# Spreading one row of factors by TensorE, reordering loads at the start, interleaving two kinds of weight blocks, and dividing the last scale

## The diff under test

The first norm's factors are no longer broadcast from DRAM to 128 partitions (1 MB landed) but loaded as one row of 8 KB; four matmuls with a row of constants spread them into PSUM, and VectorE copies them out. x comes in four pieces per half, and the first four weight units are issued between its halves. ScalarE's and VectorE's order of splits at the start is changed to match. Gate and grouped jobs alternate; the products of a grouped job go into the buffer of the gate, are split once per group, and the activation buffers a and b swap roles from there on. The last norm's factors are multiplied in before the row's factor is known, and ScalarE and VectorE then each scale two of the four pieces.

```diff
@@ sync
-            e.dma_start(resid[:, 0, :], x_in[:, 0, :]).then_inc(*x_ready[0].inc("x", by=16))
-            load_row(0, "mix_pre", t["mix_pre_gain"][0])
-            loads(1)
-            e.dma_start(resid[:, 1, :], x_in[:, 1, :]).then_inc(*x_ready[1].inc("x", by=16))
+            for c, cols in enumerate(PIECES):
+                e.dma_start(resid[:, 0, cols], x_in[:, 0, cols]).then_inc(*x_ready[c].inc("x", by=16))
+            loads(RAW_SLOTS - 1)
+            for c, cols in enumerate(PIECES):
+                e.dma_start(resid[:, 1, cols], x_in[:, 1, cols]).then_inc(
+                    *x_ready[len(PIECES) + c].inc("x", by=16))
...
-                for c, cols in enumerate(PIECES):
-                    e.wait_ge(*row_scaled.at(("final", half, c)))
+                for c in (2, 0, 3, 1):
+                    cols = PIECES[c]
+                    e.wait_ge(*(finished if c < 2 else row_scaled).at(("final", half, c)))
                     e.dma_start(out_v[:, half, cols], wide_rows[:, half, cols]).then_inc(*stored.inc("out", by=16))
@@ order of the jobs
+        gates_and_groups = [("gate", 0, pool_gate[0])]
+        for i in range(1, len(pool_gate)):
+            gates_and_groups += [("gate", i, pool_gate[i]), ("group", i - 1, group_jobs[i - 1])]
+        gates_and_groups.append(("group", len(group_jobs) - 1, group_jobs[-1]))
@@ tensor
+            e.wait_ge(*gain_ready.at("mix_pre"))
+            e.wait_ge(*consts_made.at("ones"))
+            for c, cols in enumerate(PIECES):
+                e.matmul(banks[:, c, :], mean_ones[0:1, :], rows[0][0:1, cols], start=True, stop=True).then_inc(
+                    *gain_spread.inc(c))
             e.wait_ge(*ident_ready.at("ident"))
             run_all(turned("mix", 0, 1))
@@ scalar
+            e.dma_start(rows[0][0:1, :], t["mix_pre_gain"]).then_inc(*gain_ready.inc("mix_pre", by=16))
...
             squares_of_x(0)
+            highs(1)
             for n, _ in enumerate(turned("mix", 0, "a", 1)):
-                if n > 0:
-                    high_of(n - 1)
-            for n in range(4, SPLIT_SLOTS):
-                high_of(n)
-
+                if n > 1:
+                    highs(n - 1)
+            highs(RAW_SLOTS)
             squares_of_x(1)
+            highs(SPLIT_SLOTS - 1)
             run_all(turned("mix", 1, "a", 0))
...
+            def final_norm(half):
+                e.wait_ge(*rstd_made.at(("final", half)))
+                for c in range(2):
+                    n = wide_rows[:, half, PIECES[c]]
+                    e.wait_ge(*product.at(("final", half, c)))
+                    e.activation(n, n, ACT.Copy, scale=rstd[:, half:half + 1]).then_inc(
+                        *finished.inc(("final", half, c)))
@@ vector
+            for c, cols in enumerate(PIECES):
+                e.wait_ge(*gain_spread.at(3))
+                e.tensor_scalar(rows[0][:, cols], banks[:, c, :], float(D_A), None, ALU.mult).then_inc(
+                    *gain_kept.inc(c))
             e.wait_ge(*squashed.at("table"))
             mean_squares("mix", 0, ("mix", 0, 3))
             scale_rows("mix", 0, 0, "mix_pre")
             for n, _ in enumerate(turned("mix", 0, "a", 1)):
                 if n > 0:
-                    low_of(n - 1)
-            for n in range(4, SPLIT_SLOTS):
-                low_of(n)
-
+                    lows(n - 1)
+            lows(SPLIT_SLOTS - 3)
             mean_squares("mix", 1, ("mix", 1, 3))
+            lows(SPLIT_SLOTS - 2)
             scale_rows("mix", 1, 0, "mix_pre")
+            lows(SPLIT_SLOTS - 1)
...
-            for i, job in enumerate(pool_gate):
+            for kind, i, job in gates_and_groups:
                 units_of(job)
                 gather(job)
+                if kind == "group":
+                    k = 2 * i
+                    y = silu_gate[:, k:k + 2, :]
+                    e.wait_ge(*gathered.at((job.id, 0)))
+                    e.wait_ge(*gate_scaled.at(k + 1))
+                    e.tensor_tensor(y, value_of(job), y, ALU.mult).then_inc(*product.inc(("grp", i)))
+                    value_free[job.pair] = (product, ("grp", i))
+                    if i % jobs_g == jobs_g - 1:
+                        g = i // jobs_g
+                        split(("grp", g), "b", slice(g * tiles_g, (g + 1) * tiles_g), BOTH,
+                              silu_gate[:, g * tiles_g:(g + 1) * tiles_g, :])
+                    continue
...
+            def take_gained(c, half):
+                cols = PIECES[c]
+                take_added(proj_b[c], c, half)
+                e.wait_ge(*taken.at((proj_b[c].id, half)))
+                e.tensor_tensor(wide_rows[:, half, cols], resid[:, half, cols], rows[0][:, cols], ALU.mult).then_inc(
+                    *product.inc(("final", half, c)))
+
             def final_norm(half):
...
-                for c, cols in enumerate(PIECES):
-                    e.scalar_tensor_tensor(n[:, cols], h[:, cols], rstd[:, half:half + 1], rows[0][:, cols],
-                                           ALU.mult, ALU.mult).then_inc(*row_scaled.inc(("final", half, c)))
-                yield
+                for c in (2, 3):
+                    n = wide_rows[:, half, PIECES[c]]
+                    e.wait_ge(*product.at(("final", half, c)))
+                    e.tensor_scalar(n, n, rstd[:, half:half + 1], None, ALU.mult).then_inc(
+                        *row_scaled.inc(("final", half, c)))
```

More of the change, by code:

```diff
@@ L181, in build @@
         ident_ready = signal("ident_ready")
-        x_ready = [signal(f"x_ready{i}") for i in range(HALVES)]
+        x_ready = [signal(f"x_ready{i}") for i in range(HALVES * len(PIECES))]
+        gain_ready = signal("gain_ready")
         row_ready = [signal(f"row_ready{i}") for i in range(2)]
@@ L188, in build @@
         unit_used = signal("unit_used")
+        gain_spread = signal("gain_spread")
         rows_turned = signal("rows_turned")
@@ L203, in build @@
         normed = signal("normed")
+        finished = signal("finished")
         squashed = signal("squashed")
@@ L216, in build @@
         consts_made = signal("consts_made")
+        gain_kept = signal("gain_kept")
         mean_square = signal("mean_square")
@@ L258, in build @@
         grp = [narrow_jobs(w_grp[g], tiles_g, 0, group_dim) for g in range(N_POOL)]
+        group_jobs = [j for g in grp for j in g]
+        gates_and_groups = [("gate", 0, pool_gate[0])]
+        for i in range(1, len(pool_gate)):
+            gates_and_groups += [("gate", i, pool_gate[i]), ("group", i - 1, group_jobs[i - 1])]
+        gates_and_groups.append(("group", len(group_jobs) - 1, group_jobs[-1]))
         proj_a = wide_jobs(w_out_a)
@@ L270, in build @@
             order += up[s] + down[s - 1]
-        order += down[-1] + pool_u + pool_gate + [j for g in grp for j in g] + proj_a
+        order += down[-1] + pool_u + [j for _, _, j in gates_and_groups] + proj_a
         order += vals + keys + [j for b in queries for j in b] + gates + proj_b
@@ L694, in tensor @@
                            lambda: run_all(turned("pool", 1, 0, before=("pool", 0))))
-            for job in pool_u[2:] + pool_gate:
+            for job in pool_u[2:]:
                 narrow(job, "a", by_four("pool"))
-            for g in range(N_POOL):
-                for job in grp[g]:
-                    narrow(job, "b", lambda k, h: ("pooled", k // tiles_g), g * tiles_g)
+            for kind, i, job in gates_and_groups:
+                if kind == "gate":
+                    narrow(job, "a", by_four("pool"))
+                else:
+                    narrow(job, "b", lambda k, h: ("pooled", k // tiles_g), i // jobs_g * tiles_g)
             def gated_comes(k, h):
-                return ("grp", k // tiles_g, (k % tiles_g) // 2)
+                return "grp", k // tiles_g
             for job in proj_a[:-1]:
-                wide(job, "a", gated_comes)
-            wide_by_half(proj_a[-1:], "a", gated_comes, 0, lambda: turned("keys", 0, 2, 1, ("pool", 1)))
+                wide(job, "b", gated_comes)
+            wide_by_half(proj_a[-1:], "b", gated_comes, 0, lambda: turned("keys", 0, 2, 1, ("pool", 1)))
             aside.finish()
@@ L710, in second_keys @@
                 yield
-            wide_by_half(vals[0:1], "b", by_four("keys"), 0, second_keys)
+            wide_by_half(vals[0:1], "a", by_four("keys"), 0, second_keys)
             aside.finish()
@@ L716, in tensor @@
             for job in vals[1:]:
-                wide(job, "b", by_four("keys"))
+                wide(job, "a", by_four("keys"))
             for job in keys:
-                narrow(job, "b", by_four("keys"))
+                narrow(job, "a", by_four("keys"))
             heads_done = 0
@@ L766, in tensor @@
                 for g, job in enumerate(queries[b]):
-                    narrow(job, "a", by_four("queries"))
+                    narrow(job, "b", by_four("queries"))
                     if g == 0 and b >= 2:
@@ L786, in tensor @@
             for job in proj_b[:-1]:
```

(95 more changed lines are left out.)

7 lines of the change are left out of this document (3 added, 4 removed).

## The computation

```python
u = rms_norm(h, mix_pre_gain)          # h is x, (256, 2048); the first norm
p = u @ w_in                           # first product
...                                    # convolutions, w_out, feed-forward
hdn = rmsnorm(x, norm_a)
proj = hdn @ w_in_a                    # 2048 x 4096
u, gate = proj[..., :2048], proj[..., 2048:]
pooled = multiscale_causal_pool(u)     # four groups of 512 features
y = einsum('bsgc,gcd->bsgd', pooled, w_grp_a).reshape(b, s, 2048) * scale_a
x = x + (y * silu(gate)) @ w_out_a
...                                    # keys, values, queries, attention
x = x + (merged * silu(gate)) @ w_out_b
return rmsnorm(x, norm_f)              # the last norm
```

## Where the time went without the edit

| | |
|---|---|
| median of 3 runs | 2087.19 us (2086.46 to 2089.46) |
| profiled execution, its own time | 2090.05 us |
| its span | 2088.2 us |
| mean granted TensorE clock | 0.995 |
| PE busy (share of the span) | 2039.8 us (98%) |
| PE weight loads | 1787.0 us (86%) |
| DVE busy | 1413.1 us (68%) |
| ACT busy | 1014.3 us (49%) |
| read from DRAM | 378.20 MB, 183 GB/s over the span |

### Its profile

One profiled execution on the slowest core, in us unless ns is written; L12 is line 12 of the kernel. 1 busy time (PEld: TensorE's weight loads), 2 busy tenths in 40 slices (PEclk: granted clock), 3 DMA queues, 4 the chain that ended last, 5 costly groups with the idle time before them and its releaser, 6 DMA issues.

```text
span 2088.2 us, 28640 instructions
## 1 busy us (share of the span) xinstructions
PE 2039.8 (98%) x11624; PEld 1787.0 (86%) x11624; DVE 1413.1 (68%) x1733; ACT 1014.3 (49%) x1352; POOL 8.0 (0%) x19
## 2 busy tenths in 40 slices
PE   6999999999999999999999998999999999999998
PEld 6999987988888888888879887887888888888886
DVE  5999856664655556555576756556577888888754
ACT  4666565444444444444445555445444455454542
POOL 0000000000000000000000000000000000000000
PEclk9999999999999999999999999999999999999999
DMA  6665646666566565666645565655566544545573
GB/s 217 196 186 164 191 135 232 212 199 201 190 187 196 187 195 189 188 196 189 194 147 162 170 215 161 222 189 193 184 197 188 160 156 147 181 147 160 173 260 109
DMA packets 305860, 384.28 MB, mean 184 GB/s; under 512 B 11673, under 2 KB 237209, under 8 KB 303936
## 3 DMA queue, kind: packets, MB, share of 16 engines
q1 hardware_dynamic: 305536, 382.22, 57.3%
q10 hardware_dynamic: 192, 0.23, 0.0%
HBM read 378.20 MB, written 4.19 MB: 183 GB/s over the span
## 4 chain that ended last, share of the span: by engine, by line
PE 92%; DVE 2%; issue 2%; DMA 2%; ACT 1%; SPq 0%; POOL 0%; DVEq 0%; POOLq 0%; ACTq 0%
PE job_banks L517 32%; PE job_banks L520 16%; PE job_banks L560 10%; PE job_banks L562 10%; PE job_banks L561 10%; PE job_banks L489 3%; PE job_banks L488 3%; PE job_banks L490 3%; PE aux_banks L740 1%; DMA raw_weights<-in_w_in 1%; ACT weights_high L803 1%; DVE weights_low L1185 1%; PE aux_banks L597 1%; PE aux_banks L562 0%; PE aux_banks L561 0%
## 5 line engine op out<-in xcount | busy, mean ns | idle before, releaser
L1185 DVE TENSOR_TENSOR weights_low<-raw_weights,weights_high 128x1024 fp32r<-128x1024 f32 x696 | 841.4, 1223 | 507.8 <-ACT weights_high L803 502.3
L803 ACT ACTIVATE weights_high<-raw_weights 128x1024 fp32r<-128x1024 f32 x696 | 727.6, 1056 | 623.5 <-PE job_banks L520 255.1
L517 PE MATMUL job_banks<-act_a,weights_high 128*128 128x512 f32 (+1 forms) x2816 | 854.7, 386 | 11.1 <-DVE weights_low L1185 6.4
L520 PEld LDWEIGHTS job_banks<-act_a,weights_low 128*128 128x128 f32 x2768 | 513.1, 190 | 108.1
L520 PE MATMUL job_banks<-act_a,weights_low 128*128 128x256 f32 (+1 forms) x2768 | 539.6, 277 | 0.0
L517 PEld LDWEIGHTS job_banks<-act_a,weights_high 128*128 128x128 f32 x2816 | 432.2, 191 | 13.6 <-DVE weights_low L1185 7.2
L560 PE MATMUL job_banks<-weights_high,act_b 128*128 128x512 f32 x864 | 337.5, 391 | 0.2 <-DVE act_b L1208 0.2
L562 PE MATMUL job_banks<-weights_high,act_b 128*128 128x512 f32 x864 | 336.4, 389 | 0.0
L561 PE MATMUL job_banks<-weights_low,act_b 128*128 128x512 f32 x864 | 336.4, 389 | 0.0
L562 PEld LDWEIGHTS job_banks<-weights_high,act_b 128*128 128x128 f32 x864 | 162.3, 188 | 33.8
L560 PEld LDWEIGHTS job_banks<-weights_high,act_b 128*128 128x128 f32 x864 | 162.5, 188 | 33.5 <-issue 0.4
(11 more groups left out here) (133 smaller groups left out, 1416.5 us busy)
## 6 DMA issues: line engine op xcount, KB each, us to landing
raw_weights<-in_w_up SPq DMA_DIRECT2D x128, 512.0 KB, 3.8
raw_weights<-in_w_down SPq DMA_DIRECT2D x128, 512.0 KB, 4.5
raw_weights<-in_w_in_b SPq DMA_DIRECT2D x128, 512.0 KB, 4.1
raw_weights<-in_w_in SPq DMA_DIRECT2D x80, 512.0 KB, 3.7
raw_weights<-in_w_in_a SPq DMA_DIRECT2D x64, 512.0 KB, 4.6
raw_weights<-in_w_out SPq DMA_DIRECT2D x32, 512.0 KB, 5.6
raw_weights<-in_w_out_a SPq DMA_DIRECT2D x32, 512.0 KB, 4.2
raw_weights<-in_w_v SPq DMA_DIRECT2D x32, 512.0 KB, 4.3
```

The lines of the kernel that those rows point to most:

```text
L517: made = e.matmul(o_both, wh[:, k, f * P:(f + 1) * P], rhs, start=opens, stop=False)
L520: made = e.matmul(o[:, 0, low_toks], wl[:, k, f * P:(f + 1) * P], x[:, first + kt, 0, low_toks], start=False, stop=kt == job.tiles - 1)
L803: e.activation(high[:, s, :], raw[:, r, :], ACT.Copy).then_inc(*high_done.inc(n))
L1185: e.tensor_tensor(low[:, s, :], raw[:, r, :], high[:, s, :].bitcast(F32), ALU.subtract).then_inc(*low_done.inc(n))
```

## A guess before measuring

TensorE was taken to bound the kernel, busy for 98% of the span; 2087.2 less 5 (start), 6.5 (gates and groups) and 1 (end) gave 2074.7 us, range 2069 to 2081.

## Timing with the edit

The edit hardly moved the run time (-0.23%).

| | before | after |
|---|---|---|
| median, 11 runs each | 2086.90 us (2085.87 to 2089.54) | 2082.77 us (2080.30 to 2087.02) |
| ratio, 95% interval | | 0.9977 (0.9969 to 0.9986) |
| profiled execution's span | 2088.2 us | 2079.8 us |
| its mean granted clock | 0.995 | 0.996 |

The kernel became faster by 0.23%, 4.8 us by the ratio (2.9 to 6.5): clear of noise, but less than half of what was forecast. The two profiled executions differ by 8.4 us, more than the medians, so the traces are compared stage by stage. The marks are the first product over x's second half, the addition that closes the last job ahead of the gates, the first product of the output projection behind the groups, and the last addition to the residual.

The account below looks back on a forecast made before the run.

Parts of the forecast that it names:

- the three places where TensorE stood idle: Start, gates and groups, and end of the kernel: the only idle time of TensorE the change could take.
- taking turns between gates and groups saves 6.5 of the 11.0 us lost in that stage: Gates and groups: alternating jobs avoids most waits for banks behind ScalarE and VectorE; 6.5 us saved.
- 2.5 at the end: End of gates and groups: some 2.5 us stay lost, where two groups stand close behind the last gate.
- every hand-over to cost 0.2 us: Gates and groups: a gate's bank is free 2.9 us after that gate's end, against 2.8 for the group between.
- the weights land earlier and the first products start at 14 to 17, saving 5 us: Start: without the broadcast and with x's second half behind four units, products start before 20.07; 5 us saved.
- the later scaling, foreseen at up to 3 us: Start: factors arrive by four matmuls and four copies, so scaling of x starts up to 3 us after 9.97.
- the work over the first half follows without a hole: Start: work over x's first half runs on without a gap behind the earlier first products; part of the 5 us.
- the end saves 1 us: End: four scalings of 2.74 us in a row become two beside two; 1 us saved, stores still issued singly.
- the rival that was named: Start loses 3 us to late scaling, and alternating costs what grouping did: about 2090 us; slower given 0.03.

## Review

### Why the prediction was wrong

The direction was right and the three places where TensorE stood idle were the right ones, but the forecast of 2074.7 us asked for 12.5 us and the change brought 4.8 by the ratio of the runs. The main cause of the measured outcome is that TensorE's stops were shortened much less than forecast. By the traces the start gained 2.0 us: its second weight unit is still held up by small loads, and the first product comes at 19.62 us instead of 20.07. The gates and groups gained 1.7: only the shorter chain behind a group helped, and VectorE's backlog held the first return to a gate for 1.89 us, with a slow clock behind it. The end gained 0.2. That is 3.9 together.

*That taking turns between gates and groups saves 6.5 of the 11.0 us lost in that stage* is the step that failed most. (By its own terms, six returns to a gate at 0.2 us and 2.5 at the end, 7.3 would have been saved.) The stage took 120.24 us before and 118.55 after. Two things were missed:

- The forecast compared turns with the old way of closing a group, where a split of the job stood between its addition and the return of its bank. The change also shortens that chain. With only the order put back, all gates first, and all else as changed, the stage took 116.90 us, 3.34 less than before, and the kernel 0.9970 of the time before, against 0.9977 with turns, which is no difference beyond their intervals. So taking turns gained nothing that shows here; the shorter chain alone accounts for the gain, as groups in the old order then follow one another in 3.64 us instead of 4.20.
- The forecast took every hand-over to cost 0.2 us. The later ones cost 0.62: a round of a gate and a group takes 14.55 us and its five units 5 x 2.785 = 13.93; the recorded wait is 0.38, and no wait accounts for the rest. The first cost more: VectorE was still behind with the last group's means and closed the second gate late, TensorE stood 1.89 us, and its clock fell to a mean of 0.61 over 4.4 us, which took another 1.56. With four additions of those means left out, the wait was 0.38, there was no fall, and the stage took 115.45 us, 3.1 less: 1.5 of the wait and 1.56 of the clock. That part is shown in the trace; the timed runs (2082.95 us) do not show it, because the clock falls elsewhere in some executions.

The clock decides what is left of the stage's gain. Of three traces with turns and full means two have a fall behind the first return to a gate (118.55 and 118.14 us) and one, with x loaded in whole halves, has none (116.61). The kernel before had a fall in its groups too, but lost nothing by it, as the additions that set the groups' pace stayed 4.20 us apart.

*That the weights land earlier and the first products start at 14 to 17, saving 5 us* failed in its size. The weights did land earlier, at 14.81 and 16.17 against 17.70, and the later scaling, foreseen at up to 3 us, came out at 13.12 against 9.97. But the first product started at 19.62 against 20.07, because ScalarE's list now takes two weight units before the first split of x and the second of them came at 16.17. What held the second unit up is a group of loads that the forecast never looked at: with six small loads of convolution and scale vectors issued late, the two units came at 9.21 and 10.72, and the first product at 17.71. With each half of x loaded whole instead of in four pieces, the first unit came at 10.84, but the second still at 15.51. With the small loads late the second half still began only at 36.85 against 37.98, as VectorE's list has the last low part behind the scaling of the second half, and a later clock fall took its share. Of the 2.0 us saved at the start, 0.45 come from the first product and 0.9 from a wait ahead of the second half's turning that is gone because x's second half is now normalised in time (its scaling starts at 30.82 instead of 36.45); the other 0.6 is faster turning. That the work over the first half follows without a hole was right, but starting earlier was not where most of the gain came from.

*That the end saves 1 us* failed in its size as well: 0.2 us. The scaling did fall from 2.74 to 1.33 us and the last store was issued 0.8 us sooner after the last addition to the residual, but it then took 2.74 us to the end of the span instead of 2.17, with four stores of 256 KB issued within 1.80 us.

Of the rival that was named, a slower kernel of about 2090 us, the first half, a start that loses 3 us, did not happen; its second half, that alternating may cost what grouping did, is close to what the runs showed.

### What to carry to other kernels

When a change reorders work and also shortens a chain, cost the new chain in the old order first: here that alone gave as much as the stage gained. Before an early load is counted as landing earlier, list every other load in flight then, small ones too, and then read the engines' fixed lists for what they do before the work that you hope to start. A wait on a bank is set by the list of the engine that frees it, so look a stage back for a backlog before putting short jobs behind long ones.

### What the runs showed of the hardware

Six small loads of 156 KB together held up loads of half a megabyte by more than 5 us: the second weight unit came at 16.17 with them issued at the start and at 10.72 with them issued later. The DMA rows of the first 24 us (40 slices of 0.6 us) show it as a tail. The changed kernel:

```profile
GB/s 0 0 27 232 212 248 212 225 304 317 254 329 358 381 365 370 343 246 116 68 227 348 398 292 116 283 372 294 290 27 26 27 24 24 85 251 377 208 154 319
```

and with the small loads issued behind ScalarE's eighth split of a unit:

```profile
GB/s 0 0 27 222 265 254 180 261 267 224 317 367 369 367 377 370 355 348 350 355 370 376 382 389 184 119 17 0 0 0 0 96 297 382 147 157 283 336 172 285
```

From 17.4 to 20.4 us the first moves 24 to 27 GB/s, about a sixteenth of the 380 to 398 at its peak, and the mean busy share of the 16 DMA engines is 0.07 from 18 to 20 us. That is what one engine of 16 at work would give; that the last parts of larger loads wait behind the small ones on that engine is a reading, as no view here shows single engines. With the small loads late the tail at this place is gone. The kernel before has it too (24 to 38 GB/s from 16.8 to 20.4 us), and its first unit came at 17.70, within it. The largest of the small loads has 31 rows of 4 KB. The Trainium skill, "DMA: Bandwidth & Descriptors", section "Why a DMA increments its semaphore by 16 and not by 1", says that a DMA is spread over the largest number of engines up to 16 that divides the size of the slowest dimension on both of its sides, which makes one engine for 31 rows. The trace agrees with that, by the rate of its tail; no run gave this load another shape.

TensorE's clock fell to half behind some waits and not behind others of much the same length. Behind 1.89 us at the first return to a gate it fell in the changed kernel, behind 1.49 us at the same place with each half of x loaded whole it did not; behind 2.12 us between the first groups, with all gates first, it did not, behind 2.0 us ahead of the output projection it did in some executions and not in others. A fall cost 1.5 to 1.6 us where TensorE set the pace (1.56 at the first return to a gate; 3.42 us against 1.91 for the turning of x's second half at 0.50), and nothing in the groups of the kernel before, whose pace VectorE's additions set. The 6.7 us between the fastest and the slowest run of the changed kernel go with its mean clock: its runs at a mean clock of 0.997 took 2080.3 to 2082.9 us, the one at 0.994 took 2087.0. A gain of 2 us is therefore read from a stage of the trace, with the granted clock beside it, rather than from a handful of times.
